# A hybrid decoder step: a fourth buffer for the pairs' states, a broadcast from high and low rows, a moved weight split, and smaller moves

### What does this kernel compute?

```python
h = x + 0.5 * _rmsnorm(_swiglu(_rmsnorm(x, gains[0]), f1g, f1u, f1d), gains[1])
m, ... = _mixer(_rmsnorm(h, gains[2]), ...)
h = h + _rmsnorm(m, gains[3])
h = h + 0.5 * _rmsnorm(_swiglu(_rmsnorm(h, gains[4]), f2g, f2u, f2d), gains[5])
```

```python
cum = jnp.cumsum(ac, axis=1)
seg = cum[:, :, None, :] - cum[:, None, :, :]
Lm = jnp.where(tril, jnp.exp(jnp.where(tril, seg, 0.0)), 0.0)
scores = jnp.einsum('bthn,bshn->btsh', cc, bc) * Lm
S_new = jnp.exp(last)[...] * S + jnp.einsum('bshn,bshp->bhpn', bc * (dtc * jnp.exp(last - cum))[..., None], xc)
```

### What was edited?

- **States.** A fourth buffer SIN3, placed in XH, which is free once the last gate unit has been read; SyncE waits for that unit and loads pair 3 ahead of the loop. Pair i uses SIN[i % 4], and the loop loads pair i + 4. The fetch of the fourth w_out unit moves from behind pair 4 to behind pair 5.
- **Broadcast.** CUMT becomes fp32r. Rows 0 to 15 hold the rounded sums, rows 32 to 47 what the rounding left (one more VectorE operation, ahead of the taps of group 2), and rows 16 to 31 are cleared by GpSimd. PICK, 48 rows, has ones in rows c and 32 + c of column c. The broadcast is one product with 48 rows in fp32r instead of one with 16 rows in plain 32-bit form.
- **CO.** Three copies, one for each bank; `turned(0)` waits bank by bank.
- **Norms.** VectorE splits the next unit behind the six sums instead of ahead of them. One dummy instead of three. ScalarE's table load moves ahead of an earlier unit in the ffn blocks and goes away at the mixer's norm, where the table is loaded already.

```diff
-    CUMT, at = place("CUMT", [32 + MH, T], F32, at)
+    CUMT, at = place("CUMT", [32 + MH, T], F32R, at)
...
+    PICK, at = place("PICK", [32 + MH, MH], F32R, at)
...
-    SIN = (SIN0, SIN1, SIN2)
...
+    SIN3, e4 = place("SIN3", [P, NB, KD], F32, e4)
     assert e4 <= at_xl
+    SIN = (SIN0, SIN1, SIN2, SIN3)
...
 # SyncE
-            sp.wait_ge(ms_stored[i % 3].sem, ms_stored[i % 3].after(l, i // 3 * 16))
+            sp.wait_ge(ms_stored[i % 4].sem, ms_stored[i % 4].after(l, i // 4 * 16))
...
             ssm_state_in(l, 2)
+            last_gate = unit(U_IN + 25)
+            sp.wait_ge(unit_done.sem, unit_done.after(l, last_gate[1]) + 1)
+            ssm_state_in(l, 3)
             for i in range(PAIRS):
                 ssm_states_out(l, i)
-                if i + 3 < PAIRS:
-                    ssm_state_in(l, i + 3)
-                if i == 4:
+                if i + 4 < PAIRS:
+                    ssm_state_in(l, i + 4)
+                if i == 5:
                     fetch_rows(l, a["w_out"], unit(U_OUT + 3), 3 * 256)
...
 # GpSimd
+        pool.wait_ge(dsel_ready.sem, 3)
+        nc.gpsimd.tensor_copy(PICK[:], DSEL[0:32 + MH]).then_inc(dsel_ready.sem, 1)
...
+                    pool.wait_ge(dturn_ready.sem, dturn_ready.after(l, 1))
+                    nc.gpsimd.memset(CUMT[0:32].bitcast(F32), 0.0).then_inc(zeros_ready.sem, 1)
...
 # ScalarE
         def post_norm(l, i, last_unit):
-            nc.scalar.preload_act_table_set("natural_log_exp_and_others")
...
                 split_hi(l, unit(down + 3, i))
+            nc.scalar.preload_act_table_set("natural_log_exp_and_others")
             split_hi(l, unit(down + 10))
...
-            copy(CO[:].rearrange("p (b c) -> p b c", b=3), PS[0:27, 0:3, :]).then_inc(co_ready.sem, 1)
-            act.wait_ge(co_ready.sem, co_ready.after(l, 1))
+            for b in range(3):
+                copy(CO[:, b * 512:(b + 1) * 512], PS[0:27, b, :]).then_inc(co_ready.sem, 1)
+            act.wait_ge(co_ready.sem, co_ready.after(l, 3))
...
 # VectorE
                 V.tensor_tensor(SQ[:, 0], SQ[:, 0], SQ[:, m], ALU.add).then_inc(sqsum_ready.sem, 1)
+            if i < 2:
+                split_lo(l, unit(last_unit + 1))
+            elif l + 1 < LAYERS:
+                split_lo(l + 1, unit(0))
             dve.wait_ge(rinv_ready.sem, rinv_ready.after(l, 2 * i + 2))
...
             split_lo(l, unit(down + 10))
-            if f == 0:
-                split_lo(l, unit(down + 11))
-            elif l + 1 < LAYERS:
-                split_lo(l + 1, unit(0))
...
             for q in (1, 2):
+                if q == 2:
+                    dve.wait_ge(cum_ready.sem, cum_ready.after(l, 2))
+                    r = slice(32, 32 + MH)
+                    V.tensor_tensor(CUMT[r, :], PS[r, 0, 0:T], CUMT[r, :].bitcast(F32), ALU.subtract).then_inc(cum_ready.sem, 1)
...
-            for i in range(4, 9):
+            for i in range(4, 8):
                 split_lo(l, unit(U_OUT + i))
...
 # TensorE
-            hold_clock(4, 3).then_inc(bank_free.sem, 1)
+            hold_clock(4, 1).then_inc(bank_free.sem, 1)
...
-                    r = slice(32 * h, 32 * h + MH)
-                    c = 32 * h + 2 * i + h
-                    q = pe.matmul(PS[:, 4 + h, 0:T], IDENT[r, c:c + 1].broadcast_to([MH, P]), CUMT[r, :], start=True, stop=True)
+                    c = 2 * i + h
+                    q = pe.matmul(PS[:, 4 + h, 0:T], PICK[:, c:c + 1].broadcast_to([32 + MH, P]), CUMT[:], start=True, stop=True)
...
+                    if j == 0 and k % 4 == 0:
+                        pe.wait_ge(co_ready.sem, co_ready.after(l, k // 4 + 1))
                     q = pe.transpose(PS[0:tn, (b + k // 4) if k < 8 else bb, c:c + P], XC[:, k, t0:t0 + tn], IDENT[:])
...
-            pe.wait_ge(co_ready.sem, co_ready.after(l, 1))
```

More of the change, by code:

```diff
@@ L1474, in spans @@
             if i == 0:
-                dve.wait_ge(cum_ready.sem, cum_ready.after(l, 4))
+                dve.wait_ge(cum_ready.sem, cum_ready.after(l, 5))
             if i > 1:
@@ L1960, in mamba @@
             by_columns(l, unit(U_IN + 24), (6, 7))
-            pe.wait_ge(cum_ready.sem, cum_ready.after(l, 4))
+            pe.wait_ge(cum_ready.sem, cum_ready.after(l, 5))
             pe.wait_ge(cs_ready.sem, cs_ready.after(l, 2))
@@ L2020, in mamba @@
                 cc = slice(i * P, (i + 1) * P)
[L2022 removed]
+                pe.wait_ge(ms_in[i % 4].sem, ms_in[i % 4].after(l, (i // 4 + 1) * 16))
                 if i:
```

27 lines of the change are left out of this document (13 added, 14 removed).

### Where does the old version spend its time?

How to read it: one execution, slowest core, us unless ns; L and a number is a source line. 1 busy time by engine, 2 the same in 40 slices (tenths; PEclk the granted TensorE clock), 3 DMA queues, 4 the chain that set the end, 5 groups by cost and what they waited for, 6 DMA issues and landing times.

```text
span 1756.0 us, 32478 instructions
## 1 busy us (share of the span) xinstructions
PE 1711.6 (97%) x14050; PEld 1632.3 (93%) x14050; DVE 987.4 (56%) x1220; ACT 795.5 (45%) x974; POOL 254.1 (14%) x159
## 2 busy tenths in 40 slices
PE   8999999999999999999999999999999999999998
PEld 7999999988886999999999999999888879999998
DVE  6445346758586555454364443568495874644533
ACT  5454235433475454542354442444334753644423
POOL 0111000032313002110011110000504220111100
PEclk9999999999998999999999999999999999999999
DMA  5444443554545434444434544344545364345442
GB/s 156 153 156 143 144 147 119 159 151 133 163 148 143 138 105 154 146 155 144 151 115 146 158 150 143 109 151 147 157 123 177 121 181 139 104 145 164 144 145 77
DMA packets 237499, 250.37 MB, mean 143 GB/s; under 512 B 6936, under 2 KB 221664, under 8 KB 237398
## 3 DMA queue, kind: packets, MB, share of 16 engines
q1 hardware_dynamic: 199280, 230.18, 41.2%
q10 hardware_dynamic: 38118, 18.72, 3.8%
HBM read 228.36 MB, written 20.52 MB: 142 GB/s over the span
## 4 chain that ended last, share of the span: by engine, by line
PE 84%; DVE 7%; ACT 4%; issue 2%; DMA 2%; ACTq 0%; SPq 0%; DVEq 0%
PE PS L1651 25%; PE PS L1653 25%; PE PS L1652 25%; ACT WH L694 1%; DVE ACC L1347 1%; DMA ssm_sample<-SIN 1%; DVE WL L1119 1%; PE PS L1903 1%; PE PS L1768 1%; DVE MS L1259 1%; PE PS L1684 1%; DVE X L1264 1%; PE PS L2044 1%; PE PS L2026 1%; PE PS L1892 1%
## 5 line engine op out<-in xcount | busy, mean ns | idle before, releaser
L1119 DVE TENSOR_TENSOR WL<-RAW,WH 128x2048 fp32r<-128x2048 f32 x198 | 461.0, 2328 | 422.9 <-ACT WH L694 422.6
L1651 PE MATMUL PS<-XH,WH 128*128 128x320 f32 x2140 | 676.7, 316 | 7.9 <-ACT KF L829 2.6
L1653 PE MATMUL PS<-XH,WL 128*128 128x320 f32 x2140 | 661.7, 309 | 0.0
L1652 PE MATMUL PS<-XL,WH 128*128 128x320 f32 x2140 | 661.5, 309 | 0.0
L694 ACT ACTIVATE WH<-RAW 128x2048 fp32r<-128x2048 f32 (+1 forms) x202 | 383.0, 1896 | 522.3 <-PE PS L1653 522.0
L1651 PEld LDWEIGHTS PS<-XH,WH 128*128 128x128 f32 x2140 | 402.1, 188 | 35.2 <-issue 16.3
L1652 PEld LDWEIGHTS PS<-XL,WH 128*128 128x128 f32 x2140 | 402.3, 188 | 2.0 <-issue 0.2
L1653 PEld LDWEIGHTS PS<-XH,WL 128*128 128x128 f32 x2140 | 402.1, 188 | 0.0
L1651 PE MATMUL PS<-HH,WH 128*128 (+1 forms) x1054 | 329.1, 312 | 2.0 <-ACT SP L694 0.9
L1653 PE MATMUL PS<-HH,WL 128*128 (+1 forms) x1054 | 325.7, 309 | 0.0
L1652 PE MATMUL PS<-HL,WH 128*128 (+1 forms) x1054 | 325.7, 309 | 0.0
(11 more groups left out here) (315 smaller groups left out, 1576.3 us busy)
## 6 DMA issues: line engine op xcount, KB each, us to landing
RAW<-w_in SPq DMA_DIRECT2D x52, 1024.0 KB, 5.3
RAW<-ffn_w_gate SPq DMA_DIRECT2D x44, 1024.0 KB, 5.3
RAW<-ffn_w_up SPq DMA_DIRECT2D x44, 1024.0 KB, 5.3
RAW<-ffn_w_down SPq DMA_DIRECT2D x44, 1024.0 KB, 4.9
RAW<-w_out SPq DMA_DIRECT2D x16, 1024.0 KB, 5.0
SIN<-state_ssm SPq DMA_DIRECT2D x16, 512.0 KB, 4.2
ssm_sample<-SIN SPq DMA_DIRECT2D x16, 512.0 KB, 4.8
SIN<-state_hgrn ACTq DMA_DIRECT2D x12, 512.0 KB, 5.0
```

The source lines that it names most:

```text
L1119: V.tensor_tensor(WL[:, slot, :], RAW[:, slot, :], WH[:, slot, :].bitcast(F32), ALU.subtract).then_inc(lo_ready.sem, 1)
L1651: pe.matmul(out, wh, hi, start=first, stop=False)
L1652: pe.matmul(out, wh, lo, start=False, stop=False)
L1653: return pe.matmul(out, wl, hi, start=False, stop=last_)
```

### How fast was the old version?

| | |
|---|---|
| median of 3 runs | 1755.16 us (1755.07 to 1756.76) |
| profiled execution | 1757.84 us, span 1756.0 us |
| mean granted clock of TensorE | 0.994 |
| TensorE busy | 1711.6 us, 97% |
| VectorE busy | 987.4 us, 56% |
| ScalarE busy | 795.5 us, 45% |
| GpSimd busy | 254.1 us, 14% |
| DMA | 250.37 MB, mean 143 GB/s |

### What did the forecast say?

TensorE, busy 97% of the span, was taken as the bound, with late state loads costing waits and clock. Loops -15.0, convolution -0.6 and norms -3.4 made -19.0 us: 1755.2 to 1736.2 us, range 1732 to 1742.

### Faster or slower?

The edit saved 0.93% of the run time.

The changed kernel takes 1739.04 us (median of 4 runs, 1738.48 to 1740.32), the kernel before 1755.12 us in the runs beside it (1753.63 to 1756.76). The ratio is 0.9907 with a 95% interval of 0.9895 to 0.9919, that is 16.1 us less. The forecast was 1736.2 us with a range of 1732 to 1742. It is right in sign and range and 2.9 us too low. The profiled execution took 1739.53 us with a span of 1737.7, against 1757.84 and 1756.0 before.

The account below looks back on a forecast made before the run.

Parts of the forecast that it names:

- I take the difference over unchanged: Final sum: profiled 1757.84 us against median 1755.16, 0.15% apart; the saving of 19.0 us was subtracted from 1755.2.
- The term of 12.8 us of surplus: Pair loops: 8.2 + 4.6 us over a stall-free 40.0 us a layer, read as 5.9 waits plus 6.9 clock.
- Some 3.5 us each: Pair loops: clock loss of 6.9 us over two layers, by subtracting the 5.9 us of waits from the surplus.
- The load sets the start of pair 7: Pair loops: load lands at 32.87 and 32.31 us, behind TensorE's 32.1, by 0.8 and 0.2 us.
- A store of over 6 us: SyncE's queue in the pair loops: a sign that would make the forecast wrong.
- The broadcast: Each pair: two fp32r records take 0.41 us instead of 0.64, saving 0.23 us, mostly swallowed by the load.
- The low rows and CO: Ahead of pair 0: split copy gains 0.8 us, low rows cost 0.45, so -0.3 us a layer, -0.6 in all.
- The norms: Norm after each sub-layer: product over the sums starts 0.6 us earlier in five places, 0.37 in the last, 3.4 together.
- The late load: Rival, pair loops: longer queue rounds delay the last load and the clock falls; 1740.7 us, both layers 1745; chance 0.12.
- Queue and not buffer: Rival, pair loops: SyncE's queue is short, so the four waits stay and only the rest remains, 1751 us; chance 0.04.
- The clock at the norms: Rival: fewer dummies let TensorE's clock fall, 5 us a slow stretch, six of them 30 us, 1766 us; chance 0.03.
- broadcast isn't cheaper: Rival, pair loops: pair 7 starts at 33.7 us in both layers, 0.8 and 1.4 us later, 1738.4 us; chance 0.06.

Follow-up runs that it names:

- the two runs at full clock: Kernel before with one dummy instead of three at the norms, 1754.62 us; kernel before with only the split and table load moved, 1753.41 us; single runs.
- two other traces with four buffers: Changed kernel with eight tiny TensorE products more in layer 0, 1741.8 us; changed kernel with CO copied at once, 1743.78 us.
- the buffer alone: Kernel before with the fourth buffer, SyncE's new order and the later w_out fetch only: 1745.04 us, ratio 0.9942.
- the norms alone: Kernel before with one dummy, the split behind the sums and the table load moved: 1751.18 us, ratio 0.9979.

### Why was the prediction right, and where it was off?

**The buffer: mechanism right, size off.** The waits went, the clock stayed at 1.00, and the unhindered length of 40.0 us was met. The step that failed is the sentence "I take the difference over unchanged": the profiled execution of before lay 2.7 us above its own median, and I took that for a fixed share. It held a slow stretch of 10.2 us in layer 0 that no other trace with three buffers has. The term of 12.8 us of surplus should have been 10.3 by the medians, and the two runs at full clock show 8.3 and 8.5. What the 2 us between these are is open; the start-up alone differs by up to 1.9 us between the traces. Under it lie two steps on the clock. "Some 3.5 us each" was a mean: by layers it is 8.2 - 3.2 = 5.0 us and 4.6 - 2.7 = 1.9 us. And a late load doesn't always cost twice: a slow stretch of 3.4 us left the surplus of its layer at 4.4 and 4.6 us, where layers at full clock have 3.7 to 4.8. The hint was in reach: the 6.9 us of clock came by subtraction from one execution of a program whose waits change from run to run.

**"The load sets the start of pair 7": wrong here, by about a microsecond.** The four rounds of the queue took 556.82 - 535.30 = 21.5 us in layer 0 instead of 22.6, and TensorE was slower than forecast, so the load is there 1.1 us early, and 0.8 us in layer 1. TensorE's own work sets all pairs of the profiled execution. In two other traces with four buffers the load does set pair 7 of layer 0, by 0.2 us. A store of over 6 us, named as a sign of being wrong, occurs in layer 1 (pair 6, 6.4 us), but no load waits for it.

**The broadcast: mis-sized, 0.06 instead of 0.23 us a pair.** I priced the two records at 0.25 + 0.16 = 0.41 us. They take 0.48: the first 0.25, as read, but the last one holds TensorE longer as well. And I had no term for the product in front of them, which takes 0.10 us more than before. With the load no longer in the way, that leaves the loops at 39.60 and 39.61 us, where 39.17 and 38.61 were forecast, 1.4 us off together.

**The low rows and CO: the split right, the low rows too cheap.** Forecast -0.3 us a layer, measured -0.12. The split was to bring 0.8 us and brings the transposes forward by 0.84; the low rows were to cost 0.45 and delay CO by 0.64. The wait for CO, forecast at 1.2 us, is 1.8 us in layer 1, and 0.2 us in layer 0, where the clock was slow earlier and TensorE came late. What I had not seen is that the low rows alone can cost much more: in the one execution with them and without the split, the idle time was 2.6 us, the clock fell behind it, and the layer was 2.25 us longer.

**The norms: right in sum and mechanism, with two misses that cancel.** -3.4 forecast, -3.4 measured, all six at 2.79 us. The last norm of the kernel before served as a sample of what is left, and the two halves, tested singly, act as worked out. But the forecast had 0.6 us in five places and 0.37 in the last. The fourth norm, whose row was not read (the product over the sums started 1.26 us behind the first dummy there and not 0.90), gave 0.93, and the last gave 0.23. That these two make up for each other is luck.

**The stall in the scores: not in the forecast, -1.6 us.** That this gain came is luck: it hangs on the count of records, and eight tiny products more take it away. The buffer term was 2.5 us too large, the loops with the new broadcast 1.4 us, the convolution 0.4 us, together 4.3; the stall gave 1.6 back, which leaves 2.7 of the 2.9 us that the forecast was too low. By runs and traces the sum is -10.3 - 3.4 - 0.9 - 0.2 - 1.6 = -16.4 us, against 16.1 measured and 19.0 forecast. One slip in the range changes nothing: with 0.32 us saved a pair the loops would fall by 1.4 and 0.9 us against the forecast, and not by 1.0 and 1.3; their sum is as given.

**The rivals.** The late load did not come. "Queue and not buffer" is out, with 10.3 us from the buffer alone. The clock at the norms did not fall: between the start-up and the end of the kernel the changed kernel has one slow stretch, at 504 us, and all six distances are the same. The rival "broadcast isn't cheaper" was the nearest, in time (1738.4) and in the broadcast, though not by its path through pair 7.

### What carries over to other kernels?

When a stall is worth more than its waits, look whether the profiled execution lies at the median of the runs; if it lies above, its clock losses are partly luck, and the term must be made against the median. A slow stretch ahead of a wait can cost nothing, because the wait gets shorter by it, so compare lengths from event to event and not the sum of waits and lost clock. Before two runs are compared at a place, look whether the clock was the same in both. Where two pieces of work end together, at a norm or ahead of the convolution, cost the edits singly and in pairs: here one half of an edit was worth nothing at a norm, and the low rows without the split copy took 2.2 us a layer in the one run that had them so. If a long program has a stall with no cause in the trace inside a group of narrow products, count instructions: 16 records more or fewer far ahead of it can bring or take 1.6 us, and a gain from that is not a gain of the edit that brought it.

### What did the hardware show that was not expected?

- A stall of 1.3 to 1.7 us on TensorE that stays at one place of its stream of instructions and shows only when that place is late in a group of narrow records (59th or 75th of 80, not the 27th or the 91st).
- Waits of 1.75 us and less left the granted clock at 1.00 at the convolution. A stall of 1.67 us in the scores was followed by 1.00 for 1.3 us and then by 0.57 over 4 us, and a wait of 1.80 us for the states by 0.50 (the norms alone, layer 1), where stalls of 1.40 and 1.58 us were not followed by a drop. The length of a wait alone doesn't decide.
- The clock can fall without any wait, behind products of 16 columns, while TensorE is busy. It did so in 15 of 28 layers, in kernels of before and after alike, and whether it does changes from execution to execution. In the changed kernel it is 0.51 here and was 1.00 in the same stretch before:

```profile
504.30:507.60 3.30, 3.30 (x14) 0.51 0.27 106
```

  It cost nothing in layer 0: the wait for CO behind it shrank from 1.6 to 0.2 us.
- Two fp32r records between products of the plain 32-bit kind cost TensorE 0.58 us, of which 0.30 is their streaming: 0.10 us more at the product in front, and about 0.1 us each at the first and the last record. The plain records that they replace took 0.64 us.
